# Moving table and modulation transfers between early stages, late sums in parts, and a normalising stage without GpSimd

## The edit

- The spread is issued by SyncE in rwkv, no longer in norm0.
- The slots and load semaphores of the late modulation are made before mod; its first three loads are issued at the end of mod's stage, no longer at the start of in_a.
- The early loads of `ada_w` are all issued in setup, right behind those of `x`, without a wait for the parameters.
- The sums of the late modulation over partitions are made in five parts, after five successive outputs of in_b; the bonus product follows one output later than before.
- `add_and_normalise` uses no GpSimd: VectorE makes all additions and all low parts. With a shift, ScalarE adds it while it rounds, and VectorE's subtraction adds it too, so the separate addition of the shift goes. Three products without use are issued before the squares.

```diff
@@ column_stage: SyncE of in_a
-            if late is not None:
-                late.load_first(sp)
             st.load(sp, late)
@@ add_and_normalise
+            keep_streaming(pe, psum[:, 2], UNTIL_SQUARES)      # UNTIL_SQUARES = 3
...
-                act.activation(pair[0][:, k], scaled[:, k % 4], ACT.Copy).then_inc(rounded, 1)
+                if shift is None:
+                    act.activation(pair[0][:, k], scaled[:, k % 4], ACT.Copy).then_inc(rounded, 1)
+                else:
+                    act.activation(pair[0][:, k], scaled[:, k % 4], ACT.Identity, bias=shift(k)).then_inc(rounded, 1)
-        @block.gpsimd
-        def _(pool):
-            for k in range(1, KD, 2):
-                pool.wait_ge(moved, k + 1)
-                pool.tensor_tensor(x_t[:, k], x_t[:, k], scaled[:, k % 4], ALU.add).then_inc(odd_added, 1)
-            for k in range(0, KD, 2):
-                pool.wait_ge(rounded, k + 1)
-                pool.tensor_tensor(pair[1][:, k], scaled[:, k % 4], pair[0][:, k].bitcast(F32), ALU.subtract)\
-                    .then_inc(even_split, 1)
...
+            def add(k):
+                dve.wait_ge(moved, k + 1)
+                dve.tensor_tensor(x_t[:, k], x_t[:, k], scaled[:, k % 4], ALU.add).then_inc(added, 1)
             for k in range(KD):
                 if k >= 4:
-                    wait_added(dve, k - 4)
+                    dve.wait_ge(added, k - 3)
                 dve.scalar_tensor_tensor(scaled[:, k % 4], y(k), y_gain(k), y_rstd[:], ALU.mult, ALU.mult)\
                    .then_inc(moved, 1)
-                if k % 2 == 1:
...
+                if k >= 1:
+                    add(k - 1)
+            add(KD - 1)
...
+                if shift is None:
+                    low = dve.tensor_tensor(pair[1][:, k], scaled[:, k % 4], high, ALU.subtract)
+                else:
+                    low = dve.scalar_tensor_tensor(pair[1][:, k], scaled[:, k % 4], shift(k), high, ALU.add, ALU.subtract)
...
-                if shift is not None:
-                    dve.wait_ge(scaled_s, k + 1)
-                    dve.tensor_scalar(scaled[:, k % 4], scaled[:, k % 4], shift(k), None, ALU.add).then_inc(ready, 1)
-                if k >= 2 and k % 2 == 0:
-                    lower_odd(k - 1)
-            lower_odd(KD - 1)
+                if k >= 2:
+                    lower(k - 2)
+            lower(KD - 2)
+            lower(KD - 1)
@@ load_parameters: SyncE
-            sp.wait_ge(params, 16 * (len(rows) + len(extra)))
             load_next(sp)
@@ modulation
-        before(lambda sp: load(sp, range(1)))
+        before(lambda sp: load(sp, range(loads)))
...
-            load(sp, range(1, loads))
+            load_next(sp)                  # late.load_first: the ring's three slots
@@ RwkvInputs.by_vector, by_tensor
-        dve.wait_ge(self.late_summed, 1)
+        dve.wait_ge(self.late_summed, LATE_PARTS)              # LATE_PARTS = 5
...
-        self.late.reduce(pe, psum[:, 0]).then_inc(self.late_summed, 1)
-        for _ in range(5):
+        for part in range(LATE_PARTS):
+            self.late.reduce(pe, psum[:, 0], part, LATE_PARTS).then_inc(self.late_summed, 1)
             yield
+        yield
@@ rwkv_chunks
+        @block.sync
+        def _(sp):
+            spread(sp)
@@ first_block, norm0
-                    def load_and_spread(sp):
-                        load(sp)
-                        spread(sp)
...
-                              shift=lambda k: mod[:, k:k + 1], pair=h, load_next=load_and_spread,
+                              shift=lambda k: mod[:, k:k + 1], pair=h, load_next=load,
```

More of the change, by code:

```diff
@@ L808, in normalise @@
             beside(s, block)
+UNTIL_SQUARES = 3
 def add_and_normalise(nc, old, name, y, y_gain, y_total, x_t, gain, shift, pair, load_next):
@@ L823, in add_and_normalise @@
         const, y_summed, y_rooted = s.sem("const"), s.sem("y_summed"), s.sem("y_rooted")
-        moved, even_added, odd_added = s.sem("moved"), s.sem("even_added"), s.sem("odd_added")
+        moved, added = s.sem("moved"), s.sem("added")
         squared, used, rooted = s.sem("squared"), s.sem("used"), s.sem("rooted")
-        scaled_s, ready = s.sem("scaled"), s.sem("ready")
-        rounded, even_split, odd_split = s.sem("rounded"), s.sem("even_split"), s.sem("odd_split")
+        ready, rounded, split = s.sem("ready"), s.sem("rounded"), s.sem("split")
         block = s.block()
-        def wait_added(eng, k):
-            eng.wait_ge(even_added if k % 2 == 0 else odd_added, k // 2 + 1)
         @block.sync
@@ L854, in _ @@
             for k in range(KD):
-                wait_added(act, k)
+                act.wait_ge(added, k + 1)
                 if k >= 2:
@@ L881, in _, with lower @@
             dve.wait_ge(y_rooted, 2)
+            def add(k):
+                dve.wait_ge(moved, k + 1)
+                dve.tensor_tensor(x_t[:, k], x_t[:, k], scaled[:, k % 4], ALU.add).then_inc(added, 1)
             for k in range(KD):
                 if k >= 4:
-                    wait_added(dve, k - 4)
+                    dve.wait_ge(added, k - 3)
                 dve.scalar_tensor_tensor(scaled[:, k % 4], y(k), y_gain(k), y_rstd[:], ALU.mult, ALU.mult)\
                    .then_inc(moved, 1)
-                if k % 2 == 1:
-                    dve.wait_ge(moved, k)
-                    dve.tensor_tensor(x_t[:, k - 1], x_t[:, k - 1], scaled[:, (k - 1) % 4], ALU.add)\
-                       .then_inc(even_added, 1)
+                if k >= 1:
+                    add(k - 1)
+            add(KD - 1)
+            dve.wait_ge(added, KD)
             dve.wait_ge(rooted, 2)
-            def lower_odd(k):
+            def lower(k):
                 dve.wait_ge(rounded, k + 1)
-                dve.tensor_tensor(pair[1][:, k], scaled[:, k % 4], pair[0][:, k].bitcast(F32), ALU.subtract)\
-                   .then_inc(odd_split, 1)
+                high = pair[0][:, k].bitcast(F32)
+                if shift is None:
+                    low = dve.tensor_tensor(pair[1][:, k], scaled[:, k % 4], high, ALU.subtract)
+                else:
+                    low = dve.scalar_tensor_tensor(pair[1][:, k], scaled[:, k % 4], shift(k), high, ALU.add, ALU.subtract)
+                low.then_inc(split, 1)
             for k in range(KD):
                 if k >= 4:
-                    dve.wait_ge(even_split if k % 2 == 0 else odd_split, k // 2 - 1)
+                    dve.wait_ge(split, k - 3)
                 dve.scalar_tensor_tensor(scaled[:, k % 4], x_t[:, k], gain(k), rstd[:], ALU.mult, ALU.mult)\
-                   .then_inc(ready if shift is None else scaled_s, 1)
-                if shift is not None:
-                    dve.wait_ge(scaled_s, k + 1)
-                    dve.tensor_scalar(scaled[:, k % 4], scaled[:, k % 4], shift(k), None, ALU.add).then_inc(ready, 1)
-                if k >= 2 and k % 2 == 0:
-                    lower_odd(k - 1)
-            lower_odd(KD - 1)
+                   .then_inc(ready, 1)
+                if k >= 2:
+                    lower(k - 2)
+            lower(KD - 2)
+            lower(KD - 1)
 EARLY = 2 * KD
@@ L966, in _, with modulation @@
                    .then_inc(stored, 1)
-def modulation(nc, old, c_col, silu, ada_w, ada_b_col, mod, before, beside):
+def modulation(nc, old, c_col, silu, ada_w, ada_b_col, mod, before, beside, load_next):
     loads = EARLY // MOD_LOAD
@@ L1026, with __init__, sum_into @@
     RING, ROWS = 3, KD // 2
-    def __init__(self, silu, ada_w, ada_b_col, mod, total, ones):
+    def __init__(self, silu, ada_w, ada_b_col, mod, slots, loaded):
         self.silu, self.ada_w, self.ada_b_col, self.mod = silu, ada_w, ada_b_col, mod
+        self.slots, self.loaded = slots, loaded
+        self.next = 0
+    def sum_into(self, total, ones):
         self.total, self.ones = total, ones
@@ L1033, in place @@
         self.units = units
-        self.slots = s.sb("mod_slots", [P, self.RING, self.ROWS, MOD_LOAD * P])
-        self.loaded = [s.sem(f"mod_loaded{j}") for j in range(self.RING)]
         self.added = s.sem("mod_added")
-        self.next = 0
     def steps_until(self, u):
@@ L1078, in add_after, with reduce @@
                                          ALU.add).then_inc(self.added, 1)
-    def reduce(self, pe, psum):
-        for n in range(LATE_LOADS * MOD_LOAD):
+    def reduce(self, pe, psum, part, parts):
+        columns = LATE_LOADS * MOD_LOAD
+        for n in range(columns * part // parts, columns * (part + 1) // parts):
             t, m = divmod(n, MOD_LOAD)
@@ L1130 @@
 NCH = T // CHUNK
+LATE_PARTS = 5
 class RwkvInputs:
@@ L1310, in by_tensor, with rwkv_chunks @@
         mm.then_inc(self.bonus_summed, 1)
-def rwkv_chunks(nc, old, square, r_in, a_in, k_in, b_in, v_in, tot, mid, y, halves):
+def rwkv_chunks(nc, old, square, r_in, a_in, k_in, b_in, v_in, tot, mid, y, halves, spread):
     H = 4
@@ L2508, in first_block @@
             logit = mb("logit", [H_FOX, T])
```

(13 more changed lines are left out.)

## The program it belongs to

```python
mod = silu(c) @ ada_w + ada_b              # 1024 x 6144: six vectors of 1024
sh_m, sc_m, g_m, sh_f, sc_f, g_f = split(mod, 6)
h = rmsnorm(x, g0) * (1 + sc_m) + sh_m
p = h @ w_in                               # split: recurrent, forgetting, sparse branch
y = concat(rwkv7_mix(p_a), fox_mix(p_b), nsa_mix(p_c)) @ w_out
x = x + g_m * rmsnorm(y, g1)
h = rmsnorm(x, g2) * (1 + sc_f) + sh_f     # norm2: add, then normalise with a shift
x = x + g_f * rmsnorm(conv_ffn(h), g3)
h = rms_norm(x, ffn1_norm)                 # ffn1_n: add (of the line above), normalise, no shift
...                                        # second block
```

## The kernel as it stood

| stretch of the trace (us) | TensorE busy | VectorE busy | granted clock | DMA share, GB/s |
|---|---|---|---|---|
| 19.00 to 50.60, mod | 21.71 | 23.16 | 0.70 | 0.70, 259 |
| 70.00 to 98.00, in_a begins | 9.86 | 3.62 | 0.68 | 0.79, 287 |
| 98.00 to 170.00, rest of in_a | 67.95 | 56.11 | 0.96 | 0.85, 280 |
| 215.00 to 230.00, in_b | 15.00 | 11.78 | 0.65 | 0.25, 72 |
| 275.00 to 400.00, rwkv | 108.70 | 60.70 | 0.96 | 0.08, 21 |
| 622.00 to 641.00, norm2's second pass | 11.45 | 15.52 | 0.69 | 0.00, 0 |

### One profiled run, no edit

The page is one execution under the profiler, slowest core; times in us unless marked ns, Lnnn a source line. Parts: engine busy times, 40 slices in busy tenths (PEclk is TensorE's granted clock), DMA queues, the critical chain, the costliest instruction groups (busy, mean ns, idle before and its releaser), DMA issues. The chain is left out here.

```text
span 2500.0 us, 30343 instructions
## 1 busy us (share of the span) xinstructions
PE 2289.0 (92%) x10971; PEld 1829.5 (73%) x10971; DVE 1069.3 (43%) x1960; ACT 967.6 (39%) x1421; POOL 411.0 (16%) x408
## 2 busy tenths in 40 slices
PE   5699996997999989799999999994899998999999
PEld 3479784785688868488878787961787886888787
DVE  6575444554554522422223233149483334333322
ACT  2133213554455522444432212349575433444311
POOL 0010341331222200211110000135250000222200
PEclk7798998999999999899999999997899998999999
DMA  6872001101233232133333233201113332333331
GB/s 231 278 230 51 9 1 48 60 18 51 74 94 101 67 116 70 51 93 100 92 103 93 74 84 101 82 16 23 45 41 84 95 90 79 90 101 92 104 100 57
DMA packets 350045, 211.90 MB, mean 85 GB/s; under 512 B 21708, under 2 KB 330114, under 8 KB 349917
## 3 DMA queue, kind: packets, MB, share of 16 engines
q1 hardware_dynamic: 348955, 209.84, 28.2%
q10 hardware_dynamic: 995, 0.82, 0.1%
HBM read 206.48 MB, written 9.24 MB: 86 GB/s over the span
## 5 line engine op out<-in xcount | busy, mean ns | idle before, releaser
L227 PE MATMUL ffn_up_psum<-h_hi,ffn_up_w_hi 128*128 128x512 f32 x704 | 275.5, 391 | 0.0
L229 PE MATMUL ffn_up_psum<-h_hi,ffn_up_w_lo 128*128 128x512 f32 x704 | 273.9, 389 | 0.0
L228 PE MATMUL ffn_up_psum<-h_lo,ffn_up_w_hi 128*128 128x512 f32 x704 | 273.9, 389 | 0.0
L328 DVE TENSOR_TENSOR ffn_up_w_lo<-ffn_up_raw,ffn_up_w_hi 128x1024 fp32r<-128x1024 f32 x88 | 107.7, 1225 | 327.4 <-ACT ffn_up_w_hi L324 327.4
L324 ACT ACTIVATE ffn_up_w_hi<-ffn_up_raw 128x1024 fp32r<-128x1024 f32 x88 | 93.1, 1060 | 166.4 <-PE ffn_up_psum L229 163.2
L227 PEld LDWEIGHTS ffn_up_psum<-h_hi,ffn_up_w_hi 128*128 128x128 f32 x704 | 132.4, 188 | 28.3 <-DVE ffn_up_w_lo L328 0.5
L228 PEld LDWEIGHTS ffn_up_psum<-h_lo,ffn_up_w_hi 128*128 128x128 f32 x704 | 132.2, 188 | 28.3 <-issue 1.0
L229 PEld LDWEIGHTS ffn_up_psum<-h_hi,ffn_up_w_lo 128*128 128x128 f32 x704 | 132.1, 188 | 27.7
L227 PE MATMUL ffn_down_psum<-ffn_hidden_hi,ffn_down_w_hi 128*128 128x512 f32 x352 | 138.0, 392 | 0.0
L228 PE MATMUL ffn_down_psum<-ffn_hidden_lo,ffn_down_w_hi 128*128 128x512 f32 x352 | 137.4, 390 | 0.0
L229 PE MATMUL ffn_down_psum<-ffn_hidden_hi,ffn_down_w_lo 128*128 128x512 f32 x352 | 137.4, 390 | 0.0
(11 more groups left out here) (672 smaller groups left out, 5431.0 us busy)
## 6 DMA issues: line engine op xcount, KB each, us to landing
conv_up_raw<-in_ffn_up_dram SPq DMA_DIRECT2D x44, 512.0 KB, 3.7
ffn_up_raw<-in_ffn_w_gate_dram SPq DMA_DIRECT2D x44, 512.0 KB, 3.7
ffn_up_raw<-in_ffn_w_up_dram SPq DMA_DIRECT2D x44, 512.0 KB, 3.7
ffn_down_raw<-in_ffn_w_down_dram SPq DMA_DIRECT2D x32, 704.0 KB, 4.5
in_a_mod_slots<-in_ada_w_dram SPq DMA_DIRECT2D x16, 1024.0 KB, 6.9
branches_raw<-in_w_in_dram SPq DMA_DIRECT2D x24, 512.0 KB, 3.6
down_raw<-in_ffn_down_dram SPq DMA_DIRECT2D x16, 704.0 KB, 4.5
mod_slots<-in_ada_w_dram SPq DMA_DIRECT2D x4, 2048.0 KB, 14.0
```

What stands on the lines that cost most here:

```text
L227: pe.matmul(out, w_hi, r_hi, start=start, stop=False)
L228: pe.matmul(out, w_hi, r_lo, start=False, stop=False)
L229: return pe.matmul(out, w_lo, r_hi, start=False, stop=stop)
L328: dve.tensor_tensor(self.lo[:, j % PAIRS], self.raw[:, j], self.hi[:, j % PAIRS].bitcast(F32), ALU.subtract)\
```

## A guess before measuring

It took in_a, starting behind its transfers, as the largest of four early places in successive stages: 23 + 3 + 6 + 7 = 39 us, 37 granted, giving 2460 us, 8 in 10 between 2449 and 2472.

## Timing with the edit

Faster: a run takes 1.5% less time than it did.

The changed kernel takes 2459.16 us (median of four runs, 2455.76 to 2462.25) against 2497.18 us: 38.0 us less, a ratio of 0.9848 with the 95% interval [0.9836, 0.986]. The forecast was 2460. The profiled execution of the changed kernel took 2455.76 us and that of the kernel before 2501.82, so the two traces lie 46 us apart, 8 more than the medians; the table shows where that difference sits.

The account below looks back on a forecast made before the run.

Parts of the forecast that it names:

- the early modulation: Early modulation: its loads no longer wait for the parameters; VectorE's first product no earlier than SiLU at about 20.5, about 3 us.
- 6 in in_b: in_b: late sums in five parts stay at full clock, 6 and 3 us back, about 3 lost to the bonus; net 6.
- the two add-and-normalise stages: Normalising without Pool: 5.5 us less in the shifted second pass, about 1.5 in the other passes, 7 together.
- The main term: in_a: spread moved, late loads resident; begins at about 70, ends near 146 instead of 169.4, about 23 us less.
- one item: in_a: spread's move and the three late loads already resident, counted together as about 23 us less.
- The strongest case that the prediction named against itself: in_a bound by transfers at 280 GB/s, parameters some 8 us later: about 2498 us; within 0.2% 0.03, slower 0.02.
- The forecast's own worry: Early modulation: parameters arrive some 8 us later beside the early loads; part of the not-faster case, about 2498 us.
- sums at full clock: in_b: sums in five parts between full outputs stay at full clock, 6 us and 3 us back.
- the later bonus: End of in_b: bonus one output later, VectorE splits the last weights only after it, about 3 us lost.
- The second pass with the shift: First normalising with a shift: 16 VectorE operations of about 0.68 us take 11 us, 5.5 us less.
- the other passes: Normalising passes where VectorE takes over Pool's work: about 1.5 us saved together.

## Looking back

### Why the prediction was right

The forecast was 2460 us, from about 23 us in the input projection in_a, 3 in the early modulation, 6 in in_b and 7 in the two add-and-normalise stages, 37 of the sum of 39 granted; measured were 2459.16 us, 38.0 less. The main term and its mechanism were right. That the total came within 1 us is in part luck: by the runs that undo one part each, in_b's change is worth 1.1 us instead of 6 and the normalising 12.7 (8.9 in the traces) instead of 7, and the two errors cancel.

**The main cause is in_a's queue, as forecast.** Before, SyncE issued the table spread (three transfers, 7.08 MB from DRAM to DRAM) in front of in_a and then, behind it, the late modulation's first loads. One SyncE issues everything in order, and its queue took new transfers only as the spread drained: the spread's issue alone held it 17 us and the next three loads another 15 (1.47 us where no spread stood in front). VectorE waited 18.60 us for the first of them, and the split of the second weight tile stood behind that wait in VectorE's program, so TensorE idled 15 us with its weights long in memory. With the spread moved into the recurrent stage and the late loads issued during mod, the first late product didn't wait at all, and TensorE ran in_a's 13 units from 70.1 to 143.2 us, 5.6 us each, inside the forecast 5.5 to 5.9. The trace gives 24.3 us for it (26.4 at in_b's first split, less 2.1 gained in mod), the forecast was 23. Of this 4.7 us lie ahead of the first split, which waited until SyncE was done with the spread, and 18.7 between the first and the second. With these two moves undone and the rest of the change kept, the kernel took 2481.76 us: 22.6 of the 38.0 us hang on them.

The Trainium skill, "DMA: Bandwidth & Descriptors", section "Queues, rings and completion order", says that on each DMA engine the descriptors of one issuer's queue are consumed in ring order. This case's traces agree: with the spread in front, the transfers run flat at about 230 GB/s until it ends, and rise above 340 again only behind it.

**The two moves overlap, and they are not equal.** Undoing the late loads' move alone cost 2.7 us, hardly more than the runs scatter; undoing the spread's alone cost 12.5 us, and undoing both 22.6, more than the sum. Behind an empty queue a late load lands soon enough (2.52 us of wait); behind the spread even three loads in hand are not enough, because the weight loads for later units hold SyncE 11.94 us and the fourth late load is issued after them. The prediction treated the two as one item and so said nothing of this.

**The transfers of in_a didn't bind.** The strongest case that the prediction named against itself was that in_a would stay bound by its transfers at 280 GB/s. From 90 to 144 us they ran at 274 GB/s with TensorE busy 52.4 of 54 us: that rate was what TensorE's pace asked for, not the most that the transfers could reach: slices of 1.5 us in the same stage reach 412 GB/s.

**The early modulation gave 2.1 us instead of 3.** Its loads were indeed there in time, but the parameters, on ScalarE's queue, landed later beside them: their transposition began at 19.19 us instead of 16.46, waiting 1.49 us for the last of them, so ScalarE's SiLU, at whose end the forecast put VectorE's first product, ended at 22.67 instead of 20.50. The first product came at 22.70, only 0.8 us earlier than before; the other 1.3 us are a second wait that went, 1.19 us before the products of the second load. So 2.1 is near the forecast by another way than forecast. Both times show in the timeline of the changed kernel, TensorE's transposition and VectorE's first product:

```profile
19.19 0.84 PE L950 MATMUL setup_psum<-square,setup_rows 112*128 112x112 f32 x5 [1.49 <-DMA lam_in<-in_diff_lambda_dram]
...
22.70 0.48 DVE L1009 TENSOR_SCALAR mod_total<-mod_slots,silu 128x512 f32<-128x512 f32 x1 [1.26 <-ACT silu L989]
```

The forecast's own worry, that the parameters would arrive some 8 us later beside the early loads, came true at a third of the size (2.73 us). No run undoes this move alone, so both are read from traces only.

**In in_b the term was over-sized: 6 us forecast, about 1 measured.** The forecast was 9 us from sums at full clock, less 3 for the later bonus. The two traces show 4.3 us; but with the sums in one part and the bonus at its old place the kernel took 2460.23 us, only 1.1 more. In that run in_b takes 100.31 us by the same in_b code that takes 102.73 in the trace of before, so 2.4 of the 4.3 us come from elsewhere than in_b's own change. With five parts and the bonus one output earlier the kernel took 2453.72 us, 5.4 less. These two runs differ in the split of the sums alone: it is worth 6.5 us by the medians and 4.7 in in_b's span (100.31 against 95.64 us), and the later bonus eats nearly all of it. The idle time before the last output was sized about rightly (2.57 us of the forecast 3). What was missing is the clock behind it: in four of five profiled executions with this in_b (the changed kernel's and four of the variants') the granted clock of that stretch was 0.92 or 0.93, some eight products behind the idle time at 0.43 instead of 0.23 us; only in the changed kernel's own profile did it stay at 1.00. With the bonus earlier there is no such idle time, and the clock stayed at 1.00 to the end of in_b. What decides whether it falls is not shown.

**The normalising gave 8.9 us instead of 7**: 6.4 in the stage with a shift and 2.5 in the one without. With the old function put back alone the kernel took 12.7 us more, 10.2 of it in these two stages by the trace. The second pass with the shift gave 5.8 us where 5.5 were forecast; the under-sized term is the other passes, 3.1 us instead of 1.5. Besides the operation that goes, VectorE's own operations are no longer stretched: with GpSimd at work every second addition of the shift took 1.37 us instead of 0.49, and in the first pass pairs of multiplications took 2.42 us instead of 1.42. VectorE there in the kernel before, ahead of GpSimd's first addition and beside it:

```profile
606.31 1.42 DVE L885 SCALAR_TENSOR_TENSOR norm_scaled<-y,gains,norm_y_rstd 128x512 f32<-128x512 f32 x2 [3.90 <-ACT norm_y_rstd L853]
...
608.24 2.42 DVE L885 SCALAR_TENSOR_TENSOR norm_scaled<-y,gains,norm_y_rstd 128x512 f32<-128x512 f32 x2
```

So VectorE makes eight additions in that pass instead of four and still ends it sooner, in 10.2 instead of 10.8 us. In the second pass its 16 operations follow each other at 0.66 us.

The Trainium skill, "SBUF — State Buffer", section "Who interferes with whom", says that VectorE and GpSimd share a pair of ports as an exclusive lock, which an operation holds to its end. This case's traces agree: of the additions of the shift, those beside an operation of GpSimd take 1.37 us (the first 1.59), against 0.49, and end about 0.3 us after it.

### What to carry to other kernels

A large transfer that is needed late must not stand in the queue in front of small ones that are needed soon: move it into a stage whose DMA share is low, and look at how long the issuing engine itself is held, since everything behind it in its program is late too. When a piece of work is spread out to save the clock, check what its last part now delays: here one output's delay of a bonus took back nearly all that the split gave. GpSimd's help is no help where VectorE is the bound and its operations lengthen beside it.

### What the runs showed of the hardware that was not expected

- The spread moved its 7.08 MB at about 230 GB/s in front of in_a and at 199 to 244 in the recurrent stage. In front of in_a it held up everything behind it; in the recurrent stage its 33 us or so cost nothing that shows: from rwkv's first copy to norm2 the traces have 326.5 to 327.3 us with it and 326.4 to 327.9 without.
- After the same 2.57 us of idle TensorE at the end of in_b the granted clock fell to its lower level in four executions, and not in a fifth.
- Sixty-four passes of one column in one stretch took 12.53 us in one execution and 9.78 in another, as the clock fell earlier or later. In five parts between full outputs it stayed at 1.00 in five of six executions; in the sixth, with both moves undone, it fell behind the first part (0.73 over 6.4 us), and in_b took 101.48 us there.
